# First three weight chunks of a two-layer decoder trunk split by ScalarE and VectorE alone, in halves; angles folded and sines taken later

## The chip, the cores and the metric

One Trainium2 chip, all 8 cores running the same program, each on its own 128 tokens of the output. The metric is device microseconds of the slowest core; the fewer the better.

## The reference

Two layers of a causal decoder over 1024 tokens of width 1024, float32. The part that matters here is the head of layer 0:

```python
h = rmsnorm(x, norm_mix[layer])
proj = h @ w_in                     # columns: rq, rk, rv, rg, dq, dk, dv
rk = rope(to_heads(rk, 4), positions, 64, 10000.0) * (64 ** -0.5)
```

`rope` takes `cos(ang), sin(ang)` of `positions * inv`. Retention over `rq, rk, rv` and dilated attention over `dq, dk, dv` follow, then an output projection and a squared-ReLU MLP; layer 1 has sliding-window attention and another MLP.

## The kernel before

Each core computes its own 128 tokens and what it needs of the tokens before them. The tokens stand in eight tiles of 128 (`t` 0 to 7). Weights stream from memory as chunks of 128 x 2048 float32 (1 MB) through a few raw buffers (`raws`). Precision is kept by splitting every operand in a rounded high part and the rest: ScalarE copies a raw chunk to `W_hi` in a rounded type (`split` on ScalarE, L953), and VectorE subtracts for `W_lo` (L1318). For chunks that are not in the list `ALONE`, VectorE takes columns 0 to 1280 (`LO_CUT`) and GpSimd columns 1280 to 2048 (L1830). Each product is then three matmuls (`three`, L418 to L420).

The tokens come in two forms. `XT0` to `XT3` are the transposed tokens, two tiles each: ScalarE makes `hT_hi` (`turn_hi`, L963, eight pieces `d`), VectorE `hT_lo` (`turn_lo`, L1326). `XS0` to `XS3` are the same tokens in rows, for the sums of squares (`mean_square`, L973), whose inverse root (`token_rstd`, `power` on GpSimd, L1837) scales the products when ScalarE takes them out of PSUM (`ret_rows`, L1021, and `dil_values`, L1024).

Every engine runs one queue written out by hand. SP issues the transfers in the order `RK, XT0, DV0, DV1, XT1, XS0, XS1, XT2, XS2, XT3, XS3, RG0, ...`, each waiting until its raw buffer has been read: XT1 takes the buffer of RK, XS0 that of XT0, XS1 that of DV1, XT2 that of XT1, XS3 that of XT2, RG0 that of XS2. XT0 comes in two halves. A parameter block goes first, a block of constants after DV1.

TensorE runs RK tiles 0 and 1, DV tiles 0 and 1, RK 2 and 3, DV 2 and 3, RK 4 to 7, RG 6 and 7 (first half of the depth, then the second, which needs chunk RG1), RQ, and so on. It waits for a chunk by `chunk(name)` on VectorE's and GpSimd's counters, for each `d` of tile 0 on `xt_lo`, and for a PSUM bank until ScalarE has emptied the product four before: RK tile 2 waits for `ret_rows` of RK tile 0.

ScalarE's queue at the start: a dummy sine that loads the table, split of RK, `turn_hi(0)`, four sines (L1034 to L1037), splits of DV0 and DV1, `turn_hi(1)`, `mean_square(0)`, `mean_square(1)`, `ret_rows` of RK 0 and 1, `dil_values(0)`, `turn_hi(2)`. VectorE's: `angles()` (L1361 to L1385), low half of RK, `turn_lo(0)`, low halves of DV0 and DV1, `turn_lo(1)`, `token_rstd(0)`, `ret_rope(0)`, `token_rstd(1)`, `ret_rope(1)`, `turn_lo(2)`. GpSimd's: its columns of RK, DV0 and DV1, then powers, then RG0.

Of the kernel before, what the change touches and what calls it, by code (L numbers as in the profile page):

```python
# [27 lines left out]
KD = D // P  # L28
# [6 lines left out]
CHUNK = 2048  # L35
# [73 lines left out]
def build_program(nc):  # L109
# [22 lines left out]
    with ctx:  # L132
# [3 lines left out]
        def sem(name):  # L136
            return ctx.enter_context(nc.semaphore(name))
# [153 lines left out]
        def gemm_bank(n):  # L291
# [84 lines left out]
        @block.sync  # L376
        def _(sp):
            sp.dma_start(param[:, :], param_in).then_inc(param_full, 16)
            for r, name in enumerate(STREAM):
                q = RAW_BEFORE[r]  # L380
                if q is not None:

                    before = STREAM[q]
                    if before[:2] == "XT":
                        sp.wait_ge(xt_lo, KD * (int(before[2]) + 1))
                    elif before[:2] == "XS":
                        sp.wait_ge(xs_sq, int(before[2]) + 1)
                    else:
                        sp.wait_ge(w_lo_dve, WI[before] + 1)
                        sp.wait_ge(w_lo_pool, POOL_TURN[WI[before]])  # L390
# [7 lines left out]
                half = 0  # L398
                if name == "XT0":

                    half = CHUNK // 2
                    sp.dma_start(raws[RAW_AT[r]][:, 0:half], src[:, 0:half]).then_inc(xt0_half, 16)
                sp.dma_start(raws[RAW_AT[r]][:, half:CHUNK], src[:, half:CHUNK]).then_inc(raw_full[RAW_AT[r]], 16)
                if r == 3:
                    sp.dma_start(const[:, :], const_in).then_inc(const_full, 16)
            for c in range(2):

                sp.wait_ge(x_added, 11 + c)
                sp.dma_start(out[:, 512 * c:512 * (c + 1)], X[:, 1, 512 * c:512 * (c + 1)]).then_inc(stored, 16)
            sp.wait_ge(stored, 32)  # L410

        @block.tensor
        def _(pe):
# [8 lines left out]
            def chunk(name):  # L422

                pe.wait_ge(w_lo_dve, WI[name] + 1)
                pe.wait_ge(w_lo_pool, POOL_TURN[WI[name]])

# [14 lines left out]
            def project(key, names, width, off, lhs, ks=range(KD), first=False, ready=lambda d: None):  # L441
# [499 lines left out]
        def _(act):  # L941
# [12 lines left out]

            def turn_hi(k):

                src = raws[RAW_AT[RI["XT%d" % k]]]
                for d in range(KD):
                    if k == 0 and d == 0:
# [87 lines left out]
            act.wait_ge(w_lo_dve, WI["DV0"] + 1)  # L1047
            act.wait_ge(w_lo_pool, WI["DV0"] + 1)
            dil_values(0)
# [257 lines left out]
        def _(dve):  # L1307
# [12 lines left out]

            def turn_lo(k):
                src = raws[RAW_AT[RI["XT%d" % k]]]
                for d in range(KD):
                    t = slice(2 * k, 2 * k + 2)
# [33 lines left out]
            def angles():  # L1358
# [142 lines left out]

            dve.wait_ge(w_lo_pool, WI["XF1"] + 1)
            for d in range(KD):
# [313 lines left out]
        def _(pool):  # L1817
# [22 lines left out]
            pool.wait_ge(half_ready, 1)  # L1840
            split("RK", "DV0", "DV1")
            for k in range(3):
# [159 lines left out]
```

## Time and profile before

| | us |
|---|---|
| median of 3 runs (615.07 to 678.76) | 616.73 |
| the profiled execution's own time | 615.13 |
| its span on the slowest core (core 7) | 612.2 |
| spans of the eight cores | 609.2 to 612.2 |
| TensorE busy | 571.1 |
| VectorE, ScalarE, GpSimd busy | 383.4, 317.9, 181.3 |

The three runs read 678.76, 616.73 and 615.07. Times in the rows are microseconds from the start of the core's span; "idle before" is the time that an engine stood still before an instruction, with what ended it. PE is TensorE, PEld its weight loads, DVE VectorE, ACT ScalarE, POOL GpSimd, SP the engine that issues most transfers. Matmul ends are modelled, so PE's starts are the better mark.

### The profile page before, as it was taken

What the parts mean: (1) busy time and instruction counts of PE and PEld (TensorE: products, weight loads), DVE (VectorE), ACT (ScalarE), POOL (GpSimd) and SP (SyncE); (2) the same over time, 40 slices, a digit from 0 to 9 for tenths busy, and PEclk for the clock granted to TensorE, in tenths of its full rate; (3) what the DMA queues carried; (4) which work ended last, traced back from release to release, by engine and by line L of the source; (5) the groups of instructions that cost most, each with busy time, mean ns of one, the idle gap of its engine ahead of it and who ended that gap; (6) DMA issues with size and microseconds to landing.
All of it is one profiled execution on the core that took longest, in us unless ns stands there. A gap on an engine that the chain in (4) does not pass through costs nothing.

```text
span 612.1 us, 8882 instructions; the slowest of 8 cores (609.2 to 612.2 us)
## 1 busy us (share of the span) xinstructions
PE 571.1 (93%) x3608; PEld 483.2 (79%) x3608; DVE 383.4 (63%) x576; ACT 317.9 (52%) x394; POOL 181.3 (30%) x95
## 2 busy tenths in 40 slices
PE   1999999999998999899999999999996698999996
PEld 1889899888875788799999899899774466787875
DVE  6577637468838545577343333443678967979884
ACT  5684655403544664365443443443354575777662
POOL 2403993314321000026556466465213000000000
PEclk9999999999998999999999999999999699999999
DMA  8877434330413207499845635635354436999980
GB/s 267 302 243 258 146 139 149 126 138 2 137 70 136 72 29 218 152 305 346 276 181 196 210 146 206 207 140 209 133 172 137 138 127 177 306 337 344 343 290 34
DMA packets 17031, 115.43 MB, mean 189 GB/s; under 512 B 2016, under 2 KB 2272, under 8 KB 3552
## 3 DMA queue, kind: packets, MB, share of 16 engines
q1 hardware_dynamic: 15552, 108.98, 52.4%
q10 hardware_dynamic: 1440, 5.90, 3.0%
q8 instruction: 28, 0.46, 0.3%
q14 instruction: 11, 0.09, 0.0%
HBM read 114.35 MB, written 0.52 MB: 188 GB/s over the span
## 4 chain that ended last, share of the span: by engine, by line
PE 65%; DVE 15%; POOL 6%; ACT 5%; DMA 5%; issue 4%; SPq 0%; ACTq 0%; DVEq 0%
PE ps L418 19%; PE ps L420 19%; PE ps L419 19%; DVE W_lo L1318 7%; DMA raw<-w_in 4%; ACT W_hi L953 3%; POOL W_lo L1830 2%; PE ps L670 2%; PE ps L655 1%; PE ps L643 1%; POOL st L1837 1%; DMA raw<-xs_in 1%; PE ps L730 1%; PE ps L477 1%; DVE Z L1729 1%
## 5 line engine op out<-in xcount | busy, mean ns | idle before, releaser
L1318 DVE TENSOR_TENSOR W_lo<-raw,W_hi 128x2048 fp32r<-128x2048 f32 (+1 forms) x95 | 185.3, 1971 | 88.2 <-ACT W_hi L953 88.0
L953 ACT ACTIVATE W_hi<-raw 128x2048 fp32r<-128x2048 f32 x95 | 179.4, 1910 | 67.8 <-PE ps L420 33.2
L1830 POOL TENSOR_TENSOR W_lo<-raw,W_hi 128x768 fp32r<-128x768 f32 x45 | 132.4, 2948 | 188.9 <-ACT W_hi L953 188.9
L418 PE MATMUL ps<-W_hi,hT_hi 128*128 128x512 f32 (+1 forms) x256 | 95.3, 372 | 14.0 <-DVE hT_lo L1326 13.4
L420 PE MATMUL ps<-W_hi,hT_lo 128*128 128x512 f32 (+1 forms) x256 | 92.3, 361 | 0.0
L419 PE MATMUL ps<-W_lo,hT_hi 128*128 128x512 f32 (+1 forms) x256 | 92.3, 361 | 0.0
L418 PE MATMUL ps<-W_hi,a_hi 128*128 128x512 f32 x192 | 76.1, 396 | 3.6 <-DVE a_lo L1797 3.5
L419 PE MATMUL ps<-W_lo,a_hi 128*128 128x512 f32 x192 | 74.9, 390 | 0.0
L420 PE MATMUL ps<-W_hi,a_lo 128*128 128x512 f32 x192 | 74.8, 390 | 0.0
L418 PE MATMUL ps<-H_hi,W_hi 128*128 128x256 f32 x256 | 72.4, 283 | 0.0
L420 PE MATMUL ps<-H_hi,W_lo 128*128 128x256 f32 x256 | 72.4, 283 | 0.0
L419 PE MATMUL ps<-H_lo,W_hi 128*128 128x256 f32 x256 | 72.4, 283 | 0.0
L418 PEld LDWEIGHTS ps<-W_hi,hT_hi 128*128 128x128 f32 x256 | 49.4, 193 | 25.6 <-issue 19.6
L1837 POOL TENSOR_TENSOR st<-st 128x8 f32<-128x8 f32 (+3 forms) x21 | 31.1, 1483 | 98.2 <-DVE st L1333 98.1
L420 PEld LDWEIGHTS ps<-W_hi,hT_lo 128*128 128x128 f32 x256 | 49.3, 193 | 7.2
L419 PEld LDWEIGHTS ps<-W_lo,hT_hi 128*128 128x128 f32 x256 | 49.5, 193 | 5.8
L418 PEld LDWEIGHTS ps<-H_hi,W_hi 128*128 128x128 f32 x256 | 49.1, 192 | 0.8 <-issue 0.2
L419 PEld LDWEIGHTS ps<-H_lo,W_hi 128*128 128x128 f32 x256 | 49.1, 192 | 0.6
L420 PEld LDWEIGHTS ps<-H_hi,W_lo 128*128 128x128 f32 x256 | 49.1, 192 | 0.0
L418 PEld LDWEIGHTS ps<-W_hi,a_hi 128*128 128x128 f32 x192 | 36.1, 188 | 13.0 <-DVE a_lo L1797 5.5
L420 PEld LDWEIGHTS ps<-W_hi,a_lo 128*128 128x128 f32 x192 | 36.1, 188 | 7.7
L418 PE MATMUL ps<-W_hi,H_hi 128*128 128x512 f32 x96 | 39.0, 406 | 2.6 <-DVE W_lo L1318 0.9
(203 smaller groups left out, 860.7 us busy)
## 6 DMA issues: line engine op xcount, KB each, us to landing
raw<-w_in SPq DMA_DIRECT2D x92, 1024.0 KB, 6.4
raw<-xs_in SPq DMA_DIRECT2D x7, 1024.0 KB, 7.0
raw<-xt_in SPq DMA_DIRECT2D x3, 1024.0 KB, 8.0
nlm<-nlm_in ACTq DMA_DIRECT2D x2, 1024.0 KB, 6.3
gB<-gains_in ACTq DMA_DIRECT2D x3, 512.0 KB, 3.2
raw<-xt_in SPq DMA_DIRECT2D x2, 512.0 KB, 8.5
X<-xs_in ACTq DMA_DIRECT2D x1, 1024.0 KB, 8.5
bias<-bias_in ACTq DMA_DIRECT2D x1, 768.0 KB, 6.3
```

What stands on the lines that cost most here:

```text
L418: mm(o, a[0], b[0], start=first, stop=False)
L419: mm(o, a[0], b[1], start=False, stop=False)
L420: return mm(o, a[1], b[0], start=False, stop=last)
L477: last = nc.tensor.transpose(ps[:, 4 + j % 2, P * m:P * (m + 1)], kn[:, j % 2, P * m:P * (m + 1)], ident)
L643: last = mm(ps[CQ * j:CQ * (j + 1), 2 * ((w + 1) % 2) + e, P * at:P * (at + m)], qT0[r, j, i, c, :], kT0[r, tiles[at]:tiles[at] + m, j, :] ...
L655: last = nc.tensor.transpose(ps[:, 4 + u % 2, P * k:P * (k + 1)], Pm[u % P_BUFS][:, P * k:P * (k + 1)], ident)
L670: last = mm(o[HD * e:HD * (e + 1), CQ * c0:CQ * c1], V[:, tile, HD * (2 * p + e):HD * (2 * p + e + 1)], PT0[i][:, c0:c1, e, k, CQ * p:CQ * ...
L730: last = nc.tensor.transpose(banks(bank, 2)[:, P * d:P * (d + 1)], xn[:, i, P * d:P * (d + 1)], ident)
L953: A(W_hi[:, W_AT[w], :], src, ACT.Copy).then_inc(w_hi, 1)
L1318: E.tensor_tensor(W_lo[:, s, c], raws[RAW_AT[RI[name]]][:, c], W_hi[:, s, c].bitcast(f32), ALU.subtract).then_inc(w_lo_dve, 1)
L1830: E.tensor_tensor(W_lo[:, s, c], raws[RAW_AT[RI[name]]][:, c], W_hi[:, s, c].bitcast(f32), ALU.subtract).then_inc(w_lo_pool, 1)
L1837: E.tensor_tensor(dst, dst, neghalf[:, 0:dst.shape[-1]], ALU.pow).then_inc(pow_done, 1)
```

## The change

The chunks RK, DV0 and DV1 (`HALVED`) join the list `ALONE`: VectorE takes all 2048 columns of their low part and GpSimd none. Each of the three is loaded, rounded and subtracted in two halves of 1024 columns with semaphores of their own; the first half of XT0 is requested between the halves of RK, the second after them. TensorE waits for the first half of such a chunk before its first piece and for the second halfway. The last four operations of `angles()` become `folded_angles()`, which VectorE runs after the split of DV1, and the four sines on ScalarE move from behind `turn_hi(0)` to behind `turn_hi(1)`. Waits on GpSimd's counter are renumbered.

```diff
-ALONE = ["EV0", ...] + W_NAMES[WI["Q0"]:]
+HALVED = ["RK", "DV0", "DV1"]
+ALONE = HALVED + ["EV0", ...] + W_NAMES[WI["Q0"]:]
@@ sync queue
+                half, raw = CHUNK // 2, raws[RAW_AT[r]]
+                if name == "RK":
+                    sp.dma_start(raw[:, 0:half], src[:, 0:half]).then_inc(early_full[0], 16)
+                    sp.dma_start(raws[RAW_AT[RI["XT0"]]][:, 0:half], xt_in[0][:, 0:half]).then_inc(xt0_half, 16)
+                elif name in HALVED:
+                    sp.dma_start(raw[:, 0:half], src[:, 0:half]).then_inc(early_full[HALVED.index(name)], 16)
+                elif name != "XT0":
+                    half = 0
+                sp.dma_start(raw[:, half:CHUNK], src[:, half:CHUNK]).then_inc(raw_full[RAW_AT[r]], 16)
@@ tensor queue, project
-                    if first and d % per == 0:
+                    if first and name in HALVED and d % per == 0:
+                        pe.wait_ge(early_lo, HALVED.index(name) + 1)
+                    elif first and d % per == (per // 2 if name in HALVED else 0):
                         chunk(name)
@@ scalar queue
+            def split_half(name, h):
+                s, c = W_AT[WI[name]], slice(CHUNK // 2 * h, CHUNK // 2 * (h + 1))
+                if h == 0:
+                    act.wait_ge(early_full[HALVED.index(name)], 16)
+                else:
+                    raw_wait(act, name)
+                A(W_hi[:, s, c], raws[RAW_AT[RI[name]]][:, c], ACT.Copy).then_inc(early_hi if h == 0 else w_hi, 1)
@@
-            split("RK")
+            split_half("RK", 0)
             act.wait_ge(param_full, 16)
-            turn_hi(0)
+            turn_hi(0, range(KD // 2))
+            split_half("RK", 1)
+            turn_hi(0, range(KD // 2, KD))
+            for name in ("DV0", "DV1"):
+                for h in range(2):
+                    split_half(name, h)
+            act.dma_start(gnB[:, :], gn_in).then_inc(gn_full, 16)
+            turn_hi(1)
             act.wait_ge(ang_ready, 1)
             A(sinR ...), A(sinD ...), A(cosR ...), A(cosD ...)
-            split("DV0")
-            split("DV1")
-            act.dma_start(gnB[:, :], gn_in).then_inc(gn_full, 16)
-            turn_hi(1)
             mean_square(0)
@@ vector queue
-            split("RK")
-            turn_lo(0)
-            split("DV0")
-            split("DV1")
+            split_half("RK", 0)
+            turn_lo(0, range(KD // 2))
+            split_half("RK", 1)
+            turn_lo(0, range(KD // 2, KD))
+            for name in ("DV0", "DV1"):
+                for h in range(2):
+                    split_half(name, h)
+            folded_angles()
             turn_lo(1)
@@ gpsimd queue
-            split("RK", "DV0", "DV1")
```

## Rows read from the trace of the kernel before

**Rows 1.** The page, part 1: busy time, share of the span, instructions of each engine.

```profile
PE 571.1 (93%) x3608; PEld 483.2 (79%) x3608; DVE 383.4 (63%) x576; ACT 317.9 (52%) x394; POOL 181.3 (30%) x95
```

**Rows 2.** Timeline of PE, core 7: start, duration, what, idle before and its releaser.

```profile
14.22 0.55 PE L418 MATMUL ps<-W_hi,hT_hi 128*128 128x256 f32 x1 [14.22 <-DVE hT_lo L1326]
...
18.12 0.28 PE L418 MATMUL ps<-W_hi,hT_hi 128*128 128x256 f32 x1
...
21.72 0.40 PE L418 MATMUL ps<-W_hi,hT_hi 128*128 128x512 f32 x1
...
32.94 0.36 PE L418 MATMUL ps<-W_hi,hT_hi 128*128 128x256 f32 x1 [0.15 <-ACT G L1021]
...
67.95 0.47 PE L418 MATMUL ps<-W_hi,hT_hi 128*128 128x512 f32 x1 [1.13 <-POOL W_lo L1830]
```

**Rows 3.** Timeline of ACT, core 7.

```profile
8.69 1.91 ACT L953 ACTIVATE W_hi<-raw 128x2048 fp32r<-128x2048 f32 x1 [6.00 <-DMA raw<-w_in]
...
13.70 0.40 ACT L1034 ACTIVATE sinR<-ang 128x256 f32<-128x256 f32 x1
...
14.46 0.24 ACT L1037 ACTIVATE cosD<-nn 128x64 f32<-128x64 f32 x1
...
18.75 1.92 ACT L953 ACTIVATE W_hi<-raw 128x2048 fp32r<-128x2048 f32 x1 [1.32 <-DMA raw<-w_in]
...
22.53 3.31 ACT L963 ACTIVATE hT_hi<-raw,param 128x256 fp32r<-128x256 f32 x8 [1.86 <-DMA raw<-xt_in]
...
30.10 1.06 ACT L973 ACTIVATE junk<-raw 128x1024 f32<-128x1024 f32 x1 [2.05 <-DMA raw<-xs_in]
...
32.34 0.82 ACT L1021 ACTIVATE G<-ps,st 128x256 f32<-128x256 f32 x2
```

**Rows 4.** Timeline of DVE, core 7; last, durations of L1326 up to 20 us (least/median/most, ns).

```profile
8.63 0.33 DVE L1385 TENSOR_SCALAR nn<-nn 128x320 f32<-128x320 f32 x1
...
10.63 1.49 DVE L1318 TENSOR_TENSOR W_lo<-raw,W_hi 128x1280 fp32r<-128x1280 f32 x1 [1.57 <-ACT W_hi L953]
...
38.99 3.25 DVE L1326 SCALAR_TENSOR_TENSOR hT_lo<-raw,param,hT_hi 128x256 fp32r<-128x256 f32 x8
...
L1326 DVE SCALAR_TENSOR_TENSOR hT_lo<-raw,param,hT_hi x8: 470/472/2030, 12.0 to 16.4; 128x256 fp32r<-128x256 f32 x8
```

**Rows 5.** Timeline of POOL, core 7.

```profile
10.74 3.04 POOL L1830 TENSOR_TENSOR W_lo<-raw,W_hi 128x768 fp32r<-128x768 f32 x1 [9.90 <-ACT W_hi L953]
17.51 6.39 POOL L1830 TENSOR_TENSOR W_lo<-raw,W_hi 128x768 fp32r<-128x768 f32 x2 [3.73 <-ACT W_hi L953]
```

**Rows 6.** Timeline of SP's queue, core 7: XT1, then XS0 and XS1 merged.

```profile
13.88 0.33 SPq L403 DMA_DIRECT2D raw<-xt_in  x1
16.87 7.44 SPq L403 DMA_DIRECT2D raw<-xs_in  x2
```

**Rows 7.** Stretches of core 7: length, busy per engine, granted clock, DMA share, GB/s.

```profile
25.00:26.00 1.00, 1.00 (x6) 0.84 (x5) 1.00 (x3) 1.00 (x4) 0.00 (x0) 1.00 0.21 55
...
41.00:42.00 1.00, 1.00 (x6) 0.81 (x6) 1.00 (x4) 1.00 (x5) 0.00 (x0) 1.00 0.00 0
```

**Rows 8.** Timelines of core 0 (three rows), then of core 3 (two).

```profile
23.24 3.31 ACT L963 ACTIVATE hT_hi<-raw,param 128x256 fp32r<-128x256 f32 x8 [2.50 <-DMA raw<-xt_in]
...
32.05 0.82 ACT L1021 ACTIVATE G<-ps,st 128x256 f32<-128x256 f32 x2
...
68.29 0.47 PE L418 MATMUL ps<-W_hi,hT_hi 128*128 128x512 f32 x1 [1.77 <-POOL W_lo L1830]
...
22.73 3.32 ACT L963 ACTIVATE hT_hi<-raw,param 128x256 fp32r<-128x256 f32 x8 [2.38 <-DMA raw<-xt_in]
...
30.90 0.82 ACT L1021 ACTIVATE G<-ps,st 128x256 f32<-128x256 f32 x2
```

**Rows 9.** Core 7, layer 1: a late gap of PE, and the stretch after it.

```profile
475.18 0.94 PE L819 MATMUL ps<-const,q1n 128*128 128x128 f32 x4 [3.31 <-DVE q1n L1399]
...
475.00:480.00 5.00, 4.13 (x18) 2.92 (x19) 4.86 (x15) 3.66 (x14) 0.00 (x0) 0.54 0.00 0
```

More of the change, by code:

```diff
@@ L298, in build_program @@
             sem(n) for n in ("gn_full", "x_full", "g_full", "bias_full", "swm_full")]
+        early_full = [sem("early_full%d" % i) for i in range(len(HALVED))]
+        early_hi, early_lo = sem("early_hi"), sem("early_lo")
         xt0_half, xt_hi, xt_lo, xs_sq, rs_ready = [sem(n) for n in ("xt0_half", "xt_hi", "xt_lo", "xs_sq", "rs_ready")]
@@ L389, in _ @@
                         sp.wait_ge(w_lo_dve, WI[before] + 1)
-                        sp.wait_ge(w_lo_pool, POOL_TURN[WI[before]])
+                        if before not in HALVED:
+                            sp.wait_ge(w_lo_pool, POOL_TURN[WI[before]])
                 if r in (LATE, LATE + 1):
@@ L397, in _ @@
                 src = xt_in[int(name[2])] if name[:2] == "XT" else xs_in[int(name[2])] if name[:2] in ("XS", "XF") else w_in[WI[name]]
[L398 to L403, printed above, removed]
+                half, raw = CHUNK // 2, raws[RAW_AT[r]]
[7 more added lines that the diff above has]
+                sp.dma_start(raw[:, half:CHUNK], src[:, half:CHUNK]).then_inc(raw_full[RAW_AT[r]], 16)
                 if r == 3:
@@ L424, in chunk @@
                 pe.wait_ge(w_lo_dve, WI[name] + 1)
-                pe.wait_ge(w_lo_pool, POOL_TURN[WI[name]])
+                if name not in HALVED:
+                    pe.wait_ge(w_lo_pool, POOL_TURN[WI[name]])
             def pair(name, a, b):
@@ L953, in split, with turn_hi @@
                 A(W_hi[:, W_AT[w], :], src, ACT.Copy).then_inc(w_hi, 1)
-            def turn_hi(k):
+            def split_half(name, h):
[5 more added lines that the diff above has]
+                A(W_hi[:, s, c], raws[RAW_AT[RI[name]]][:, c], ACT.Copy).then_inc(early_hi if h == 0 else w_hi, 1)
+            def turn_hi(k, ds=range(KD)):
                 src = raws[RAW_AT[RI["XT%d" % k]]]
-                for d in range(KD):
+                for d in ds:
                     if k == 0 and d == 0:
@@ L1047, in _ @@
             act.wait_ge(w_lo_dve, WI["DV0"] + 1)
-            act.wait_ge(w_lo_pool, WI["DV0"] + 1)
             dil_values(0)
@@ L1319, in split, with split_half, turn_lo @@
                                 ALU.subtract).then_inc(w_lo_dve, 1)
-            def turn_lo(k):
+            def split_half(name, h):
+                s, c = W_AT[WI[name]], slice(CHUNK // 2 * h, CHUNK // 2 * (h + 1))
+                if h == 0:
+                    dve.wait_ge(early_hi, HALVED.index(name) + 1)
+                else:
+                    dve.wait_ge(w_hi, WI[name] + 1)
+                E.tensor_tensor(W_lo[:, s, c], raws[RAW_AT[RI[name]]][:, c], W_hi[:, s, c].bitcast(f32),
+                                ALU.subtract).then_inc(early_lo if h == 0 else w_lo_dve, 1)
+            def turn_lo(k, ds=range(KD)):
                 src = raws[RAW_AT[RI["XT%d" % k]]]
-                for d in range(KD):
+                for d in ds:
                     t = slice(2 * k, 2 * k + 2)
@@ L1376, in angles, with folded_angles @@
                     step.did(E.scalar_tensor_tensor(ang[:, :, :], nn[:, :, :], -part, ang[:, :, :], ALU.mult, ALU.add))
+            def folded_angles():
                 step.wait()
@@ L1499, in silu_gate @@
                 step.did(E.tensor_tensor(gate[i][:, :], gate[i][:, :], gexp[i][:, :], ALU.mult))
-            dve.wait_ge(w_lo_pool, WI["XF1"] + 1)
+            dve.wait_ge(w_lo_pool, POOL_TURN[WI["XF1"]])
             for d in range(KD):
```

2 lines of the change are left out of this document (1 added, 1 removed).

## Prediction, made before the changed kernel ran

> **What bounds the kernel now.** I read the page first: its busy row [rows 1] says that TensorE (PE) is busy 93% of the span, so a change away from PE pays only where it shortens a stretch in which PE waits, or moves such a stretch. The timeline of PE [rows 2] shows those stretches for the first 110 us. PE starts at 14.22. From 14.22 to 18.12 its 19 steps between 256-column matmuls are 0.21 us each (256 columns in 0.21 us is the lower of the two clock levels, 1.2 GHz, though the granted clock column reads 1.00 there); the 30 steps from 18.12 to 21.72 are 0.12 us each. The two DV tiles take from 21.72 to 32.8, RK tile 2 starts at 32.94 after a wait of 0.15 us, and the second half of RG starts at 67.95 after 1.13 us. That is nearly all of PE's idle time there: the first 14.22 us, 0.15 and 1.13.
>
> What ends those waits? For the start: ScalarE (ACT) gets RK at 8.69 [rows 3] and rounds it for 1.91 us; then VectorE (DVE) and GpSimd (POOL) take its low halves [rows 4, 5]. POOL needs 3.04 us from 10.74, so to 13.78. The first of the eight hT_lo of DVE took 2.03 us where the median is 0.47 [rows 4]; it starts at 12.04 (10.63 and 1.49 for RK's low half, less overlap) and ends at 14.07. PE follows 0.15 us later. So POOL's part of RK sets PE's start.
>
> For RK tile 2 the other condition is that ACT has emptied the bank of RK tile 0: at 32.34 [rows 3], behind the squares of XS1, which landed at 30.10. PE was there at the same moment (0.15 us of wait). This second chain goes on without PE: DVE rotates tiles 0 and 1, splits XT2 from 38.99 for 3.25 us [rows 4], that frees the buffer for which SP (the DMA queue) holds back XS3 and RG0, and POOL's part of RG1 is what PE waits for at 67.95. From 41.00 to 42.00 the DMA engines are idle [rows 7]: from there on the transfers wait for the chain, not the chain for bandwidth. I call it the token chain; whatever moves its 32.34 moves 67.95 too.
>
> **The change, part by part.** *Halved transfers.* The bytes ahead of each chunk are the same; only RK's second half and the first half of XT0 change places. From RK (8.69) to DV1 (18.75) [rows 3] three chunks' worth of bytes after RK land in 10.06 us, 1.68 us per half. So the halves land at about: RK a 7.0, XT0 a 8.7, RK b 10.4, XT0 b 12.1, DV0 a 13.7, DV0 b 15.4, DV1 a 17.1, DV1 b 18.75. Four more issues on SP cost some 0.33 us each (an issue of XT1 [rows 6]) and hide behind the data that are already queued. Bounds for RK a: 6 to 8.7. The cover gone, each issue would delay XT1's request, which has its room from about 12.7.
>
> *ACT.* A half costs 1.05 us (1.91 halved, plus a fixed tenth; the squares over 1024 columns take 1.06 [rows 3]). ACT then does RK a 7.0 to 8.1, four turns of XT0 at 0.41 (3.31 for eight [rows 3]) 8.7 to 10.4, RK b to 11.5, the other four turns 12.1 to 13.8, DV0 a to 14.8, DV0 b 15.4 to 16.5, DV1 a 17.1 to 18.2, DV1 b 18.8 to 19.8. It is waiting for data nearly throughout.
>
> *DVE and POOL.* POOL's three pieces go (3.04, and 6.39 for two [rows 5]). DVE takes 1024 columns in 1.2 us (1.49 for 1280 [rows 4], scaled). RK a is done at 9.4, the first hT_lo at 9.9 (0.47 now, nothing of POOL beside it), so PE starts at about **10.1, 4.1 us earlier**. The folding, whose last operation of 0.33 us ended at 8.96 [rows 4], leaves the front of DVE's queue; otherwise the first split would wait for it, since 9.0 is later than 8.1.
>
> *PE after that.* Twelve matmuls at 0.21 bring it to 12.6; then it needs RK b's low half (11.4 to 12.6) and the fifth hT_lo (13.1): a stall of 0.5. The rest of tile 0 and tile 1 end at about 18.3. DV0 b is split by 17.8, DV1 b by 21.1, PE needs them at 19.7 and 22.4: no stall. The DV tiles take 11.1 as before, so **PE is ready for RK tile 2 at about 29.4** instead of 32.8.
>
> *What is late next.* RK tile 2 still waits for ACT. On ACT after the change: XT1 lands at 22.53, as before (same bytes ahead), eight turns end at 25.7, then the four sines, which stood at 13.70 to 14.70 beside nothing urgent [rows 3], cost **1.0 us here on the chain** (their angles are ready: DV1 b's low half ends at 21.1, the four folding operations take 1.6, so 22.7). Squares of XS0 2.24, of XS1 2.24 (30.10 to 32.34 [rows 3]): 31.2. This needs XS1 by 29.0. Its slot was freed by POOL at 23.90 [rows 5], SP issued it there (the stretch of XS0 and XS1 ends at 24.31 [rows 6]) and the DMA engines stood nearly empty for it, share 0.21 between 25.00 and 26.00 [rows 7]. Now DVE frees the slot at 21.1, the hole closes, and XS1 follows XS0 by one chunk: XS0 was in by about 25.4, where the hole stands, and a chunk takes 3.3, so 28.7. That just fits. So the token chain goes from 32.34 to 31.2, **1.1 us earlier on core 7**, and PE then stands idle from 29.4 to 31.8.
>
> *Other cores.* By the same formula (XT1's landing and 8.7) core 0 goes from 32.05 to 31.9 and core 3 from 30.90 to 31.4 [rows 8]: on core 3 the sines cost more than the earlier XS1 gives, because XS1 was not late there. Core 0 has one of the longest spans, and waits 1.77 us at RG1 [rows 8]. The slowest core thus gains between 0.1 and 1.1 us; I take **0.6**.
>
> *Work per engine later.* The renumbered waits on POOL's counter ask for the same events. DVE's extra 2304 columns (2.3 us) lie in its idle time before 21; uncovered they would cost that. POOL's later queue starts from a wait in any case.
>
> **The sum.** The profiled execution's own time is 615.13 (span 612.1 and 3 around it): 4.1 earlier start, of which 3.0 to 4.0 becomes the new wait before RK tile 2, leaves 0.6: 614.5. The three runs shown have their median 1.6 above that execution, another run lies on it; in the middle of the two I start from 616.1 and predict **615.5**.
>
> **Rivals.** *The clock falls in the new gap (slower).* PE's gap is 31.8 less 29.4, 2.4 us, up to 3.4 where XS1 or XT1 is later. In the trace a gap of 3.31 us before 475.18 was followed by a stretch with a mean granted clock of 0.54 [rows 9]; the waits of 1.13 us and less were not followed by any fall. 2.4 lies between. At the lower level each matmul of RK tiles 2 and 3 takes 0.21 instead of 0.12 us. If it lasts as long as the slow stretch at the start, 18 matmuls, it costs 1.7 us; twice as long, 3.2 us. Against it stand the chain's gain of 0.6 and PE's cover at RG1 of 1.1 (which goes with the chain), so it makes the kernel slower once more than 18 matmuls run low: 616.1 less 0.6 less 1.1 and 1.7 or 3.2, so 616.1 to 617.6. The Trainium skill, "TensorE: Matmul & The Clock Gate", Part 1, states that an idle stretch lets the clock drop back to its lower level until activity has lifted it again; with that rule as the judge this rival would be the likelier the closer the gap comes to the one at 475; the trace agrees at 3.31 us and shows nothing for 2.4. Chance 0.22.
>
> *Only bandwidth counts, and XT1 or XS1 lands elsewhere.* If halving makes the first three chunks slower by a tenth (their 10 us become 11), XT1 is 1 us late and the token chain gains nothing: 616.1. If XT1 gains from being asked for 1.2 us earlier (13.88 before), the chain gains up to 2.2: 613.9. For either speaks that RK to DV1 come at 1.68 us a half and XT1 at 3.8 us a chunk, with the constants between, which a busier queue could shift both ways. Chance 0.15 together, a little more for later.
>
> *The whole early start is carried through.* PE would be 4.1 us earlier at the end: 612.0. It needs RK tile 2 to find its bank free at 29.4, so squares of XS1 that end 1.8 us before the sum above; ACT's own work after XT1 forbids it. Chance 0.04.
>
> *The halving does nothing for the start*, because the halves land with their neighbours at 8.7 or later: PE starts at 12 instead of 10. The wait before RK tile 2 absorbs it, the end is that of my forecast. It is in its chance, 0.56. The rest, 0.03, is what I don't see.
>
> **Numbers.** Forecast 615.5, with 0.56. The range takes in the late transfers and the earlier XT1 (613.9 to 616.1), the clock rival (to 617.6), and 0.9 for the spread between undisturbed runs: 612.9 to 618.3. About 2% (12 us) is what a measurement of this kernel can tell from no change; no case reaches it, so within 2% gets 0.97, faster 0.015 and slower 0.015.
>
> **What would show it.** Right: PE's first matmul near 10; a stall below 1 us near 13; no stall at 18 to 29; PE idle 2 to 3 us before RK tile 2, released by ACT's G; the sines at about 26 on ACT right before the squares; DMA share near 1 at 25 to 26; the first G between 30.9 and 32; POOL's piece of RG1 still ending PE's wait near 67. Wrong: matmul steps of 0.21 us after RK tile 2's start (the clock rival); XT1 landing after 23.5 or before 21.5; a first G before 30; PE waiting for DV0 or DV1.

## The result, and the profile after

The changed kernel is slower by a third of a percent: its time over that of the kernel before is 1.0035, with a 95% interval of 1.0022 to 1.0047, so 2.2 us of 616. I had forecast 0.6 us less. Within 2% it is "the same", but the sign is beyond doubt, and it is the other one. The profiled executions say the same on a larger scale: own time 618.11 us where it was 615.13, span of the slowest core 616.2 where it was 612.2. (The median over all 22 timed runs of the changed kernel, 626.65 us, means little: in many executions one die ran at a lowered clock, which the ratios leave out, and since that left few for e8 and e11 to e14 below, and for e12 and e14 none in which all cores kept their clock, I also give there how much later the slowest core of an undisturbed die was than the same for the kernel before.)

The first part of the page, of the slowest core, now core 6, answers to [rows 1]:

```profile
PE 572.9 (93%) x3608; PEld 485.1 (79%) x3608; DVE 385.3 (63%) x579; ACT 319.0 (52%) x397; POOL 172.0 (28%) x92
```

POOL has 9.3 us less of work and DVE 1.9 more, as the change says. PE's busy time grew by 1.8 us although it does the same 3608 matmuls, so some of them ran at the lower clock.

PE's timeline on core 6 (start, duration, what, idle before and its releaser), to be held against [rows 2]:

```profile
10.23 0.55 PE L425 MATMUL ps<-W_hi,hT_hi 128*128 128x256 f32 x1 [10.23 <-DVE hT_lo L1357]
...
16.67 0.55 PE L425 MATMUL ps<-W_hi,hT_hi 128*128 128x256 f32 x1 [3.54 <-DVE hT_lo L1357]
...
35.89 0.35 PE L425 MATMUL ps<-W_hi,hT_hi 128*128 128x256 f32 x1 [1.86 <-ACT G L1040]
...
71.79 0.47 PE L425 MATMUL ps<-W_hi,hT_hi 128*128 128x512 f32 x1 [2.03 <-POOL W_lo L1868]
...
72.84 0.63 PE L425 MATMUL ps<-W_hi,hT_hi 128*128 128x512 f32 x1
73.27 0.63 PE L426 MATMUL ps<-W_lo,hT_hi 128*128 128x512 f32 x1
```

PE does start early: at 10.23, and at 9.4 to 10.3 on the eight cores, where 13.4 to 14.4 stood (14.22 on core 7). Then it waits 3.54 us for the second half of XT0, then 1.86 us for the bank of RK tile 0, and at 71.79 for POOL's part of RG1: 3.8 us later than the 67.95 of core 7 before. After that last wait its steps between matmuls of 512 columns are 0.43 us, the lower clock level, for seven of them, where the others take 0.23.

ACT's timeline on core 6 shows why, against [rows 3]:

```profile
6.01 1.06 ACT L972 ACTIVATE W_hi<-raw 128x1024 fp32r<-128x1024 f32 x1 [3.34 <-DMA raw<-w_in]
9.06 1.71 ACT L982 ACTIVATE hT_hi<-raw,param 128x256 fp32r<-128x256 f32 x4 [1.99 <-DMA raw<-xt_in]
10.84 1.06 ACT L972 ACTIVATE W_hi<-raw 128x1024 fp32r<-128x1024 f32 x1
15.50 1.71 ACT L982 ACTIVATE hT_hi<-raw,param 128x256 fp32r<-128x256 f32 x4 [3.60 <-DMA raw<-xt_in]
...
22.08 1.06 ACT L972 ACTIVATE W_hi<-raw 128x1024 fp32r<-128x1024 f32 x1 [0.15 <-DMA raw<-w_in]
...
26.72 3.31 ACT L982 ACTIVATE hT_hi<-raw,param 128x256 fp32r<-128x256 f32 x8 [3.58 <-DMA raw<-xt_in]
29.94 0.40 ACT L1060 ACTIVATE sinR<-ang 128x256 f32<-128x256 f32 x1
...
35.29 0.82 ACT L1040 ACTIVATE G<-ps,st 128x256 f32<-128x256 f32 x2
...
115.50 0.69 ACT L1120 ACTIVATE v_own<-ps,st 128x512 f32<-128x512 f32 x1 [2.28 <-PE ps L427]
```

The first half of RK is there at 6.0, earlier than I said. Everything after it is late: the second half of XT0 at 15.50 (I said 12.1), the last half of DV1 at 22.08 (18.75), XT1 at 26.72 (22.53). From XT1 to the first G it is 8.6 us, as in my formula of 8.7. Over the eight cores XT1 lands at 25.07 in the mean, before at 22.57; the first G stands at 34.00, before at 31.82; and the first v_own, a landmark near 110 us, at 112.81, before at 109.85. From there to the last a_hi near the end both kernels take the same within half a microsecond. So the 3 us are made before 110 us, and 2.2 of them before 34. XS1 is late as well: in the kernel before all eight cores wait for it after the squares of XS0, and its squares start at 29.58 in the mean; in e3 below, which differs from the change only in the place of the sines and the folding, all but one of the eight do so too, and there they start at 31.56.

The chain that ended last on core 6, followed back from 80 us (start, length, what), passes through these pieces:

```profile
13.18 13.52 DMA raw<-xt_in
26.72 3.31 ACT hT_hi L982 x8
30.94 1.05 ACT junk L992 x2
...
41.94 3.26 DVE hT_lo L1357 x8
45.59 9.79 DMA raw<-w_in
...
69.88 1.78 POOL W_lo L1868
71.79 0.47 PE ps L425
```

This is the token chain of the prediction, link by link: XT1, its turns, the squares, DVE's split of XT2 (38.99 before [rows 4]), RG0 and RG1, POOL, PE at RG1. Its first link shown here is a transfer requested at 13.18, 0.7 us **earlier** than that of core 7 before [rows 6], which took 13.5 us to arrive.

What did the DMA engines do meanwhile? Stretches of core 7 before, and then of core 7 after (columns: length, busy time of the five engines, granted clock, DMA share, GB/s):

```profile
6.00:9.00 3.00, 0.00 (x0) 0.00 (x0) 2.79 (x8) 0.31 (x1) 0.00 (x0) 1.00 0.93 340
9.00:12.00 3.00, 0.00 (x0) 0.00 (x0) 1.43 (x2) 3.00 (x5) 1.26 (x1) 1.00 1.08 285
12.00:15.00 3.00, 0.78 (x4) 0.81 (x5) 3.00 (x5) 2.70 (x9) 1.78 (x1) 1.00 0.98 330
```

```profile
6.00:9.00 3.00, 0.00 (x0) 0.00 (x0) 2.33 (x5) 1.55 (x3) 0.00 (x0) 1.00 0.97 289
9.00:12.00 3.00, 2.18 (x10) 2.21 (x11) 2.68 (x6) 2.15 (x5) 0.00 (x0) 1.00 1.12 202
12.00:15.00 3.00, 2.04 (x10) 1.78 (x9) 2.10 (x5) 1.71 (x4) 0.00 (x0) 1.00 0.90 195
```

The last two columns together are the reading. The DMA engines are as busy as before (share 0.90 to 1.12), but they move 195 to 289 GB/s instead of 285 to 340. In the mean of the eight cores the stretches give 300, 210 and 263 GB/s where they gave 337, 274 and 332; from 3 to 15 us a core has got 2.94 MB instead of 3.46. From 15 to 21 us the rate is above that of before (362 and 367 GB/s against 304 and 355), although halves of DV0 and DV1 still land there; why only the stretches up to 15 us suffer isn't shown. The half megabyte that is missing at 15 us is 1.5 us of transfer at 350 GB/s; by 21 us 0.28 MB of it are still missing, 0.8 us. XT1 is 2.5 us late. More bytes had come in ahead of it, too: summed over such stretches up to its landing, a core had moved 6.70 MB in the mean, before 6.27 (6.21 in e16 below and 6.50 in its control e15). XT1 and all that SP had requested ahead of it are 5.7 MB, so the rest is of later requests, and 0.43 MB more of it is 1.3 us at 330 GB/s. Why they get ahead of XT1 isn't shown.

### The profile page after: what moved, and what is told of

It is laid out like the page before. It is cut to its first block, busy times and chain, and to the rows that moved or that the text cites. A ratio compares the mean times of both kernels' runs of the same rounds, so it can differ in the third digit from the quotient of the medians.

```text
span 616.2 us, 8885 instructions; the slowest of 8 cores (612.0 to 616.2 us)
## 1 busy us (share of the span) xinstructions
PE 572.9 (93%) x3608; PEld 485.1 (79%) x3608; DVE 385.3 (63%) x579; ACT 319.0 (52%) x397; POOL 172.0 (28%) x92
## 4 chain that ended last, share of the span: by engine, by line
PE 67%; DVE 15%; ACT 6%; DMA 5%; issue 4%; POOL 2%; SPq 0%; ACTq 0%; DVEq 0%
PE ps L425 20%; PE ps L427 20%; PE ps L426 20%; DVE W_lo L1339 7%; DMA raw<-w_in 3%; ACT W_hi L963 3%; DMA raw<-xt_in 2%; PE ps L680 2%; PE ps L665 1%; POOL st L1875 1%; PE ps L653 1%; PE ps L740 1%; ACT junk L992 1%; PE ps L487 1%; DVE Z L1767 1%
## 5 line engine op out<-in xcount | busy, mean ns | idle before, releaser
L1339 DVE TENSOR_TENSOR W_lo<-raw,W_hi 128x2048 fp32r<-128x2048 f32 (+1 forms) x92 | 181.9, 1999 | 87.7 <-ACT W_hi L963 87.6
L963 ACT ACTIVATE W_hi<-raw 128x2048 fp32r<-128x2048 f32 x92 | 173.6, 1910 | 64.6 <-PE ps L427 31.1
L1868 POOL TENSOR_TENSOR W_lo<-raw,W_hi 128x768 fp32r<-128x768 f32 x42 | 124.3, 2966 | 177.2 <-ACT W_hi L963 177.1
L425 PEld LDWEIGHTS ps<-W_hi,hT_hi 128*128 128x128 f32 x256 | 50.3, 196 | 29.1 <-issue 22.8
## 6 DMA issues: line engine op xcount, KB each, us to landing
raw<-xt_in SPq DMA_DIRECT2D x2, 512.0 KB, 10.1
X<-xs_in ACTq DMA_DIRECT2D x1, 1024.0 KB, 10.1
```

Of the source, the lines that this page charges most:

```text
L425: mm(o, a[0], b[0], start=first, stop=False)
L963: A(W_hi[:, W_AT[w], :], src, ACT.Copy).then_inc(w_hi, 1)
L1339: E.tensor_tensor(W_lo[:, s, c], raws[RAW_AT[RI[name]]][:, c], W_hi[:, s, c].bitcast(f32), ALU.subtract).then_inc(w_lo_dve, 1)
L1868: E.tensor_tensor(W_lo[:, s, c], raws[RAW_AT[RI[name]]][:, c], W_hi[:, s, c].bitcast(f32), ALU.subtract).then_inc(w_lo_pool, 1)
```

## Experiments

My theory after reading this: reading a chunk in two column halves makes each of 128 rows a 4 KB piece that lies 8 KB from the next, and that lowers the rate of the stream; the late XT1 then sets the time. Rivals: POOL's absence (DVE late with low halves, slots freed later), the sines and the folding in their new place, the clock falling in PE's gaps, and the mere number of transfers. All ratios are to the kernel before on the same chip, with 95% intervals. XT1 and G are means over eight cores of one profiled execution; e1 to e4 were profiled on one chip and e9 on another, so their XT1 and G compare with the first two rows only roughly. MB are those from 3 to 15 us.

| kernel | ratio | PE starts | XT1 | first G | MB, 3 to 15 us |
|---|---|---|---|---|---|
| before | 1 | 13.4 to 14.4 | 22.57 | 31.82 | 3.46 |
| changed | 1.0035 | 9.4 to 10.3 | 25.07 | 34.00 | 2.94 |
| e2 before, loads halved | 1.0030 | 15.2 to 16.9 | 24.67 | 34.20 | 2.93 |
| e1 changed, loads whole | 1.0024 | 10.8 to 13.9 | 22.79 | 32.35 | 3.41 |
| e4 as e1, sines early | 1.0011 | 11.0 to 12.0 | 22.70 | 31.86 | 3.41 |
| e9 before, squares of XS1 later | 0.9967 | 13.7 to 15.2 | 23.44 | 30.69 | 3.28 |

### The halved loads alone, and the change without them

e2 is the kernel before with only the loading changed; ACT still waits for both halves:

```diff
+                half, raw = CHUNK // 2, raws[RAW_AT[r]]
+                if name == "RK":
+                    sp.dma_start(raw[:, 0:half], src[:, 0:half]).then_inc(early_full[0], 16)
+                    sp.dma_start(raws[RAW_AT[RI["XT0"]]][:, 0:half], xt_in[0][:, 0:half]).then_inc(xt0_half, 16)
+                elif name in ("DV0", "DV1"):
+                    sp.dma_start(raw[:, 0:half], src[:, 0:half]).then_inc(early_full[WI[name]], 16)
...
+                if w < 3:
+                    act.wait_ge(early_full[w], 16)
```

> The kernel before with one part of the change alone: the first three weight chunks are requested in halves, in the changed kernel's order; ScalarE waits for both halves and everything else is as before. Theory 1: XT1 lands at about 25 us, the first G at about 34, time 1.003 to 1.004 of the kernel before. Theory 2: XT1 at 22.6, time 1.000.

Measured: **1.0030 (1.0019 to 1.0041)**, nearly the whole loss of the change. ACT on its core 7:

```profile
26.20 3.31 ACT L969 ACTIVATE hT_hi<-raw,param 128x256 fp32r<-128x256 f32 x8 [2.28 <-DMA raw<-xt_in]
...
33.38 1.06 ACT L979 ACTIVATE junk<-raw 128x1024 f32<-128x1024 f32 x1 [1.65 <-DMA raw<-xs_in]
...
35.62 0.82 ACT L1027 ACTIVATE G<-ps,st 128x256 f32<-128x256 f32 x2
```

XT1 at 26.20 and G at 35.62, with POOL, sines and folding all where they were. PE waits before RK tile 2 on three cores only, by 0.33 to 0.74 us, and in the stretches 28 to 40 and 60 to 80 us the granted clock is 1.00 on all its cores: halved loads cost 0.3% with no fall of the clock. But e2 loses at two places at once. Since RK's second half comes behind XT0's first and ACT waits for both, PE starts 1.8 us later than before (15.8 and 14.0 in the mean); core 1 is the last:

```profile
16.90 0.55 PE L422 MATMUL ps<-W_hi,hT_hi 128*128 128x256 f32 x1 [16.90 <-DVE hT_lo L1332]
```

This core and three others then wait neither at RK tile 2 nor at RG1, so there the late start counts and not the late XT1. e2 alone doesn't say how its 0.3% divide.

e1 is the reverse, the change with its three chunks loaded whole (ACT, DVE, POOL, sines and folding as changed):

```diff
-                if name == "RK":
-                    sp.dma_start(raw[:, 0:half], src[:, 0:half]).then_inc(early_full[0], 16)
-                    sp.dma_start(raws[RAW_AT[RI["XT0"]]][:, 0:half], xt_in[0][:, 0:half]).then_inc(xt0_half, 16)
-                elif name in HALVED:
-                    sp.dma_start(raw[:, 0:half], src[:, 0:half]).then_inc(early_full[HALVED.index(name)], 16)
-                elif name != "XT0":
+                if name == "XT0":
+                    sp.dma_start(raw[:, 0:half], src[:, 0:half]).then_inc(xt0_half, 16)
+                else:
                     half = 0
```

> The changed kernel with one edit undone: RK, DV0 and DV1 are loaded in one transfer each again (XT0 in two as ever); the splits stay in halves, GpSimd stays out, folding and sines stay late. Theory 1 (halving the transfers slows the first stream: XT1 lands at 25.1 us on the mean of the cores instead of 22.6, and the bank of RK tile 0 is emptied at 34.0 instead of 31.8): XT1 is back at 22.6, the first G of ScalarE at 31.3 (22.6 and 8.7), PE starts at about 10.8, time 0.995 of the changed kernel, so 0.998 to 1.000 of the kernel before. Theory 2 (the late sines and the split without GpSimd are what costs, the transfers do not): XT1 stays at 25, time as the changed kernel, 1.0035.

Measured: **1.0024 (1.0012 to 1.0036)**. XT1 is back at 22.79 and the bytes are back at 3.41 MB; PE still starts some 2 us earlier than before, since ACT and DVE still split in halves. But the time does not come back: G is at 32.35, half a microsecond later than before (on another chip), though XS1 was requested at 22.8. Its core 7 (SP's queue, two stretches, and ACT's first squares of XS1) shows that closing the hole did not bring XS1 early:

```profile
15.79 7.00 SPq L407 DMA_DIRECT2D raw<-xs_in  x2
```

```profile
24.00:27.00 3.00, 3.00 (x15) 2.46 (x14) 3.00 (x8) 3.00 (x11) 0.00 (x0) 1.00 1.05 340
27.00:30.00 3.00, 3.00 (x15) 2.49 (x14) 0.25 (x2) 2.17 (x4) 0.38 (x1) 1.00 0.78 218
```

```profile
30.22 1.06 ACT L987 ACTIVATE junk<-raw 128x1024 f32<-128x1024 f32 x1 [1.02 <-DMA raw<-xs_in]
```

The share of 0.21 at 25 to 26 [rows 7] is gone, and a thinner stretch stands at 27 to 30 instead. On the six cores that wait for XS1 it lands at 29.6 to 30.9, in the mean at 30.3; before it landed at 28.6 to 30.7 on all eight, in the mean at 29.6. The chips differ, so the 0.7 us later are not to be trusted; but I had forecast 28.7. So my second step on the transfers was wrong too: requested 1 us earlier, XS1 came no earlier. Why, I can't say from these rows.

### Where the sines and the folding stand

e3 is the changed kernel with the folding and the sines put back ahead of the DV chunks; e4 is the same edit on e1.

```diff
             turn_hi(0, range(KD // 2, KD))
+            act.wait_ge(ang_ready, 1)
+            A(sinR[:, :, :], ang[:, :, 0:HALF_R], ACT.Sin)
...
             for name in ("DV0", "DV1"):
...
+            folded_angles()
             turn_lo(0, range(KD // 2, KD))
```

> The changed kernel with the folding back ahead of the second half of turn_lo(0) and the four sines back behind turn_hi(0); transfers stay in halves. Sum of the prediction: the sines stood on the token chain with 1.0 us, so the first G comes at 33.0 instead of 34.0 and the time is 0.9985 of the changed kernel, 1.002 of the one before. If the squares wait for XS1 instead (the transfers bind), the gain is below 0.3 us: 1.003 to 1.0035.

> Both edits together: whole transfers, folding and sines early; GpSimd out and splits in halves. Theory 1: XT1 at 22.6, first G at 30.3 to 30.9 (XS1 may bind), PE idle before RK tile 2 below 1.5 us, time 0.997 to 0.999 of the kernel before. Theory 2 (transfers do not matter): 1.002. If PE's clock falls in a gap, the cores with matmul steps of 0.21 us after it are the slow ones.

Measured: e3 **1.0038 (1.0024 to 1.0052)**, no better than the change: where XT1 is late, the microsecond of sines that is saved is spent waiting for XS1 (G at 33.80). e4 **1.0011 (1.0001 to 1.0020)** against e1's 1.0024 in the same group: with whole loads the new place of sines and folding costs 0.0013 of 616, 0.8 us. I had priced the sines at 1.0, but by another way: on the chain to G. That is not what the traces show. In e1 six cores of eight wait 0.2 to 1.7 us for XS1 behind sines and squares of XS0, and on them the sines only shorten that wait; in e4 all eight wait:

```profile
29.28 1.06 ACT L987 ACTIVATE junk<-raw 128x1024 f32<-128x1024 f32 x1 [1.31 <-DMA raw<-xs_in]
```

G is 0.5 us earlier in e4, as the squares of XS1 start at 29.6 in the mean instead of 30.1. The two kernels also differ in PE's gap: in e1 it waits 1.6 to 3.1 us before RK tile 2 on seven cores, and on four of them steps of 0.21 us follow; in e4 the early folding moves the stall to 16 us (1.5 to 1.9 us), no wait there is above 0.41 us, and no such steps follow. Which of these makes the 0.8 us is open.

### GpSimd taken out, alone

e6 is the kernel before with RK, DV0 and DV1 added to the list of chunks that POOL doesn't touch, nothing else.

> The kernel before with GpSimd taken out of the first three splits and nothing else: whole transfers, whole splits, sines where they were. VectorE needs 2.3 us for 2048 columns, so PE starts at 13.7 to 13.9 instead of 14.0 on the mean (10.4 plus 2.3, plus the first hT_lo of 0.5). DV1's buffer is free at 21.3 instead of 23.9. If the earlier request for XS1 were worth something, its squares would start 1 us earlier than 29.6 and the first G would come before 31.5; run 1 of the whole transfers says it is not (XS1 at 30.3 there): then XS1 stays at 29.6 and the time is 1.000.

Measured: **0.9997 (0.9983 to 1.0012)**, PE starting at 13.0 to 14.1. Taking POOL out neither helps nor harms; the work that DVE takes over is hidden, as predicted. On core 7 of e6 all eight hT_lo take 0.48 us, where before the first took 2.03 beside POOL's subtraction [rows 4]:

```profile
L1325 DVE SCALAR_TENSOR_TENSOR hT_lo<-raw,param,hT_hi x8: 476/477/478, 13.2 to 16.0; 128x256 fp32r<-128x256 f32 x8
```

The Trainium skill, "SBUF — State Buffer", Who interferes with whom, says that a DVE instruction with two inputs in SBUF contends with a GpSimd instruction that reads SBUF; the trace agrees (0.48 us each without POOL, 2.03 with it).

### Number, size, or place of the pieces

e5 loads the same halves in the same order, but from an added input that holds each half of RK, DV0 and DV1 as one contiguous block with the same values; e16 adds the two halves of XT0. e15 is the changed kernel once more, in e16's group.

```diff
-                    sp.dma_start(raw[:, 0:half], src[:, 0:half]).then_inc(early_full[0], 16)
-                    sp.dma_start(raws[RAW_AT[RI["XT0"]]][:, 0:half], xt_in[0][:, 0:half]).then_inc(xt0_half, 16)
+                    sp.dma_start(raw[:, 0:half], first_in[0]).then_inc(early_full[0], 16)
+                    sp.dma_start(raws[RAW_AT[RI["XT0"]]][:, 0:half], xhalf_in[0]).then_inc(xt0_half, 16)
```

> The changed kernel with the same six half transfers of RK, DV0 and DV1, but each half now stands in one piece in memory (an extra input, laid out beforehand), so a 4 KB row follows the one before instead of lying 8 KB away. Same packets, same order, same bytes. If it is the spacing in memory that slows the stream, the bytes moved by 15 us are 3.4 MB again (2.94 in the changed kernel), XT1 lands at 22.7, the first G at 32.4, time 1.001 to 1.0025 of the kernel before. If it is the number of transfers or the 4 KB packet itself, nothing moves: XT1 at 25, time 1.0035. XT0's halves stay apart, so a small part of the delay may stay in either case.

> The changed kernel with all eight half transfers (RK, DV0, DV1 and now XT0 too) reading rows that lie in one piece in memory. Spacing theory: the stream is that of whole transfers, 3.3 to 3.5 MB by 15 us, XT1 at 22.6 to 23.5, the first G at 32 to 33, time 0.9965 to 0.9985 of the control, 1.000 to 1.0015 of the kernel before. Number theory (more and smaller transfers are slow as such): XT1 at 25, time as the control. Halfway, as the run with six of them seemed (XT1 24.2, with 3.11 MB by 15 us): both have a part.

> The changed kernel itself, on the chip of the next two, as their control. 1.002 to 1.0045 of the kernel before; 2.1 MB moved by 12 us and 2.9 by 15; XT1 at 25.0, first G at 34.0.

Measured: e5 **1.0010 (0.9994 to 1.0025)**, XT1 24.18, 3.11 MB from 3 to 15 us. e15 **1.0039 (1.0026 to 1.0052)**, XT1 25.03, 2.82 MB. e16 **1.0017 (1.0002 to 1.0033)**, XT1 23.08, 3.29 MB. Stretches of core 3, of the control e15 and then of e16:

```profile
6.00:9.00 3.00, 0.00 (x0) 0.00 (x0) 2.31 (x5) 1.06 (x1) 0.00 (x0) 1.00 0.98 307
9.00:12.00 3.00, 1.54 (x7) 1.57 (x8) 1.95 (x6) 2.66 (x5) 0.00 (x0) 1.00 1.02 173
12.00:15.00 3.00, 1.42 (x8) 1.16 (x6) 1.90 (x3) 1.24 (x4) 0.00 (x0) 1.00 0.88 231
```

```profile
6.00:9.00 3.00, 0.00 (x0) 0.00 (x0) 2.07 (x5) 1.06 (x1) 0.00 (x0) 1.00 1.04 305
9.00:12.00 3.00, 0.72 (x3) 0.75 (x4) 2.00 (x5) 1.89 (x5) 0.00 (x0) 1.00 0.89 262
12.00:15.00 3.00, 2.62 (x15) 2.36 (x14) 2.54 (x5) 2.71 (x6) 0.00 (x0) 1.00 1.01 347
```

The same eight transfers of the same size in the same order, and in the mean of the eight cores the three stretches give 300, 303 and 332 GB/s instead of 230, 244 and 286. (The place varies: on cores 0 and 7 of e15 only the first of the three is low, 168 and 175 GB/s.) So neither the number nor the size of the transfers lowers it, but where their rows lie. XT0, whose halves alone lie apart in the kernel before, bears it out: with these contiguous too, the stretch 9 to 12 gives 315 in e14 and 314 in e17, where it gives 274 before, 280 in e9 and 267 in e1. One number doesn't fit: e5, with six of the eight halves contiguous, moved only 181 GB/s from 6 to 9 us, less than the changed kernel, and 286 and 396 after that. Between e15 and e16, on one chip, only the source layout differs: XT1 comes 1.95 us earlier, G 1.31, v_own 1.57, and the ratio falls by 0.0022, 1.4 us of the 2.4 lost. The other microsecond stays open: e1 loses as much with whole loads. In e16 all eight cores wait for XS1 (0.5 to 2.0 us), and its squares start at 30.8, so there the sines' place isn't what sets G. The Trainium skill, "DMA: Bandwidth & Descriptors", Latency and other measured facts, tells of rates that halve where rows lie 4 or 8 MiB apart instead of 512 KiB and names a contiguous layout as a cure; here rows 8 KB apart lost a fifth of the rate for some microseconds (230, 244 and 286 GB/s against 300, 303 and 332), and the same cure worked.

### The clock in PE's new gap

After its wait of 4.34 us core 7 of the changed kernel goes on like this:

```profile
35.20 0.55 PE L425 MATMUL ps<-W_hi,hT_hi 128*128 128x256 f32 x1 [4.34 <-ACT G L1040]
...
35.77 0.41 PE L427 MATMUL ps<-W_hi,hT_lo 128*128 128x256 f32 x1
...
38.11 0.28 PE L426 MATMUL ps<-W_lo,hT_hi 128*128 128x256 f32 x1
```

Some twelve matmuls come at steps of 0.21 us instead of 0.12: the clock rival is real. It happened on cores 2, 4, 5 and 7 (waits of 3.16 to 4.34 us), not on core 0 after 3.40 us, and not on cores 1, 3 and 6. On core 6, the slowest, the fall stands elsewhere, after the 2.03 us at RG1, and costs 1.6 us (ten steps from 71.79 to 75.74 take 3.95 us, and at 0.23 each would take 2.3). e13 fills the first gap with eight matmuls that nobody reads:

```diff
+                if k == 0:
+                    for n in range(8):
+                        mm(ps[:, 6, :], W_hi[:, at_chunk("DV0"), 0:P], W_hi[:, at_chunk("DV0"), 0:512], start=True, stop=True)
```

> The changed kernel with eight extra 512-column matmuls of no use between DV tile 1 and RK tile 2 (1.8 us, into a bank that nothing reads): PE's gap before RK tile 2 shrinks from 1.0 to 4.3 us to 0 to 2.5. Where the clock had fallen (four cores of eight, 12 to 23 matmuls with steps of 0.21 us after the gap) it should stay up on nearly all. If the fallen clock sets the time of the slowest core, the time falls by 1 us, to 1.001 to 1.002 of the kernel before; if the chain of the late XT1 does, it stays at 1.0035, for the slowest core of the profile (core 6) had no fall there.

Measured: 1.0031 (0.9972 to 1.0089), and 2.2 us on undisturbed dies: as slow as the change. Its core 7, from the filler on:

```profile
31.20 1.98 PE L541 MATMUL ps<-W_hi 128*128 128x512 f32 x8
33.04 0.36 PE L425 MATMUL ps<-W_hi,hT_hi 128*128 128x256 f32 x1
...
33.35 0.28 PE L427 MATMUL ps<-W_hi,hT_lo 128*128 128x256 f32 x1
```

Behind the filler no run of steps of 0.21 us follows, on any core, and nothing won that these runs could show; the changed kernel wasn't run in this group, and the interval of the ratio is wide. What the filler saved came back at RG1, where PE's waits sum to a mean of 1.35 us over the eight cores, in the changed kernel to 0.78. Together with e2, which loses 0.30% without any fall of the clock, though with a later start, that leaves the clock in this gap no part that I can measure; that it has none isn't shown. At RG1 it still fell on one core of e13 (after 2.18 us) and not on three others (2.24 to 2.28 us).

### A version that is faster

G waits for the squares of XS1, but RK tiles 0 and 1 don't need them. e9 changes only that order in the kernel before, in two places (and the same in DVE's queue):

```diff
             mean_square(0)
-            mean_square(1)
             ret_rows(("RK", 0))
             ret_rows(("RK", 1))
...
             dil_values(0)
+            mean_square(1)
...
             ret_rope(0)
-            token_rstd(1)
             ret_rope(1)
+            token_rstd(1)
```

e8 makes the same edit in e4, e11 in e1, e12 in the changed kernel; e14 is e9 with XT0's halves contiguous, e17 is e11 with the same.

> The kernel before with the squares of XS1 moved in the same way and nothing else. PE starts at 14.0 as before and had almost no wait at RK tile 2, so only the wait at RG1 (0 to 1.8 us over the cores, 0.5 on the mean) can go: time 0.998 to 1.000 of the kernel before. Against e8 it tells how much of a gain is the early start and how much the order of the squares.

> The changed kernel with whole transfers and early sines (as e4), and the squares of XS1 moved behind ret_rows of RK tiles 0 and 1 and dil_values(0) on ScalarE, its inverse root behind ret_rope(1) on VectorE: RK tiles 0 and 1 need only the squares of XS0. Theory (what swallowed PE's early start is the wait of the bank of RK tile 0 for XS1): first G at 28.3 (XT1 22.7, 3.3, 2.3) instead of 31.9, no wait of PE before RK tile 2, none or a small one at RG1, PE's start of 11.5 against 14.0 carried to the end: time 0.996 to 0.998 of the kernel before. Rival (XS1's tail holds the later chain anyway, through the squares of XS2 and the slot of XT3): 1.000 to 1.001.

> The changed kernel with whole transfers (sines and folding late, as changed), and the squares of XS1 behind ret_rows of RK tiles 0 and 1. The folding no longer stands before the second half of turn_lo(0), so PE's stall near 16 us (1.7 in e8) goes; the sines fit in ScalarE's wait for XS0. PE starts near 11.3, needs 19 us to RK tile 2 and waits there below 1 us for a first G at 30.9; RG1's wait at most 1 us. If the early start is then carried through: 0.994 to 0.996 of the kernel before. Rival (the chain over XS1 and RG1 holds the end whatever PE does): 0.9967, as for e9, where PE started at 14.2.

> The changed kernel with the squares of XS1 moved and nothing else; transfers stay in halves. XT1 lands at 25, XS0 about 28 to 29, so the first G comes at 32.5 to 33 instead of 34.0: half of what the order gave the kernel before (1.1 us at the first G, 2 us in time) or all of it: 0.998 to 1.001 of the kernel before. If halving costs as in the pairs so far (0.001 to 0.003), it stays 0.001 to 0.003 above e11 and e9.

> The kernel before with the squares moved (e9) and the two halves of XT0, which were always loaded with rows 8 KB apart, laid out in one piece each. If spacing slows the stream, the dip of the kernel before between 9 and 12 us (274 GB/s beside 337 and 332) goes to 320 or more, 0.14 MB or 0.4 us are won by 15 us, and XT1, XS1 land that much earlier: 0.999 of e9 or just not to be told from it in time. If not: the dip stays.

> What the runs point to, together: whole transfers, XT0's two halves in one piece each, GpSimd out of the first three splits, sines and folding late, squares of XS1 behind ret_rows of RK tiles 0 and 1. PE starts near 11, XT1 at 22.3, first G near 30, RG1's wait below 1 us. 0.995 to 0.998 of the kernel before, so faster than both; no faster than 0.997 if the later chain holds it.

ACT on core 0 of e9:

```profile
28.80 0.19 ACT L973 ACTIVATION_READ_ACCUMULATOR junk<-raw 128x1 f32 x1
30.54 0.84 ACT L1021 ACTIVATE G<-ps,st 128x256 f32<-128x256 f32 x2 [1.55 <-DVE st L1356]
...
32.12 1.06 ACT L973 ACTIVATE junk<-raw 128x1024 f32<-128x1024 f32 x1 [0.16 <-DMA raw<-xs_in]
```

Measured: e9 **0.9967 (0.9953 to 0.9982)**, faster than both kernels by 2.0 and 4.2 us. G no longer waits for XS1, which on this core lands at 32.12, but for DVE's row statistics of XS0. Against e6, of equal time with the kernel before and profiled on the same chip, G is 3.0 us earlier (30.69 and 33.70) and v_own 3.0 us earlier (109.96 and 112.91), while XT1 lands alike (23.44 and 23.30). That is more than the ratios say, 1.8 us, and e6's profiled execution was one of its longer ones: 619.28 us, where its median is 616.95. e17 reaches 0.9973 (0.9956 to 0.9990): the early start, whole loads and the late squares together can't be told from the late squares alone. The ratios of e8 (0.9988, 0.9956 to 1.0020), e11 (0.9944, 0.9870 to 1.0019), e12 (1.0117, 1.0036 to 1.0198) and e14 (1.0081, 1.0034 to 1.0127) settle nothing of that size, for want of undisturbed executions; by undisturbed dies they stand at -0.8, -1.2, +1.2 and -1.0 us. If one takes e12's +1.2 us against the 2.2 of the change, the late squares give the changed kernel about 1 us, less than what its late XT1 costs.

## Why the prediction was wrong

**The step that failed** is the first one on the transfers: "The bytes ahead of each chunk are the same", from which followed XT1 "unchanged at 22.53". The bytes requested ahead were the same, the rate was not, and 0.43 MB of later requests came in ahead of XT1 besides. XT1 landed at 25.07 in the mean, and the prediction's own formula (XT1 and 8.7) then gives a first G at 33.8; it stood at 34.00, where 31.2 was forecast for core 7. I counted the bytes and left out how they lie in memory; e16 against e15 shows that this costs 1.95 us of XT1 and 1.4 us of time. The list of what would show me wrong had "XT1 landing after 23.5"; that is what happened.

**The second step that failed** is "the hole closes, and XS1 follows XS0 by one chunk: 28.7". In e1, where XT1 came on time and XS1 was requested at 22.8, it landed at 30.3 in the mean of the six cores that waited for it. A hole in the DMA stretch was taken for time that an earlier request wins back.

**A step mis-sized:** the stall after PE's start, forecast at 0.5 us near 13, was 0.8 to 3.5 us, since XT0's second half came at 12.4 to 15.5 instead of 12.1. So PE was ready for RK tile 2 at 30.4 to 34.0, not at 29.4. The wait for ACT covered it, as it covered the early start.

**Right:** PE's start (10.1 forecast, 9.4 to 10.3 measured). That the early start is swallowed before RK tile 2, released by ACT's G (waits of 1.0 to 4.3 us, 2.4 forecast). DVE's extra work and POOL's absence hidden (e6). The token chain as the way from a late first G to PE's wait at RG1: core 6 shows it link by link, and e9, which only shortens this chain, is faster than the kernel before. On one chip the kernels stand in time roughly as their G does (e17 31.02, e4 31.86, e16 33.04, e3 33.80, e15 34.35), but for e1, whose G is earlier than e2's by 1.85 us and whose time is only 0.4 us less. Between chips it doesn't hold: e6 has its G at 33.70 and e5 at 33.55, at ratios of 0.9997 and 1.0010.

**Half right:** the sines. Moved back, they gave 0.8 us with whole loads (1.0 forecast) and nothing with halved ones, but mostly not by the way that I gave, since ACT waits for XS1 behind them. And no stall for the DV chunks was forecast; two cores had some, of 0.34 to 0.78 us.

**The rivals.** *The clock falls in the new gap*, 0.22: it fell on four cores of eight, yet with the gap filled (e13) no time came back that could be measured. *The transfers land elsewhere*, 0.15: the right mechanism ("halving makes the first three chunks slower by a tenth"), at too low a price. From 3 to 15 us 15% of the bytes were missing, not a tenth, and I let a late XT1 merely cancel the chain's gain, since I counted on XS1's earlier landing beside it. With XT1 at its measured 25.07 the same working, done afterwards, gives a G of 33.8 instead of 31.8 and a time of 616.1 and 2.0, so 618.1; measured was 616.1 times 1.0035, 618.3. *The whole start carried through*, 0.04: did not occur, for the reason given. The range reached to 618.3, where the result lies, but for the clock's sake and not for the transfers'.

## What to carry to other kernels

Cutting a transfer so that work can start sooner also changes how its source rows lie: cut along the rows that are contiguous, or store the halves apart, and compare GB/s at equal DMA share before trusting "the same bytes". Before an engine's start is moved forward, find the chain that the next wait hangs on; here it began with the landing of XT1 or XS1, whichever ended later on ACT, and an early start of 4 us was worth less than moving one pair of squares behind the work that doesn't need them.

## What the runs showed of the hardware

- Reading 4 KB pieces that lie 8 KB apart, eight cores at once, moved 210 and 263 GB/s per core in the stretches 9 to 12 and 12 to 15 us, against 274 and 332 with whole chunks, at DMA shares of 0.94 to 1.05 in both. On another chip it moved 230, 244 and 286 GB/s from 6 to 15 us, and the same pieces from contiguous halves gave 300, 303 and 332. What in the memory does this isn't shown.
- The length of PE's gap alone doesn't say whether its clock falls: 3.40 us without a fall on core 0 of the changed kernel, 3.16 us with one on core 2; 2.24 to 2.28 us without on three cores of e13, 2.03 us with one on core 6 of the changed kernel.
- One profiled execution has arrival times that another doesn't repeat: G stood at 31.82 in the kernel before and at 33.70 in e6, whose ratio is 0.9997. The profiled executions themselves took 615.13 and 619.28 us, on different chips: landmarks are to be read beside the time of the execution that they come from, and compared between kernels of one chip.
